# A decode step in bursts: V pages on 128 partitions, weights picked by small matmuls

## The chip, the cores and the metric

The kernel runs on one core of a Trainium2 chip. The metric is the device time of one launch in microseconds. TensorE (PE) does the matmuls, with its weight loads shown apart (PEld); VectorE (DVE), ScalarE (ACT) and GpSimd (POOL) work on elements, and SyncE (SP) issues most of the DMAs. Each engine runs its own instructions strictly in their order and waits at an instruction until the semaphores named in it stand high enough.

## The reference

One layer of a decoder on 1024 prompt tokens and on 8 sequences with 8 new tokens each. Two branches share one normalised input: softmax attention with forget gates (FoX, 8 heads of 64) and gated linear attention (GLA, 4 heads), merged by gates.

```
z = rmsnorm(x) @ w_in                       # 1024 -> 7.2k columns, for 1088 tokens
FoX prompt:  softmax(q k^T + c_q - c_k, causal) v
FoX sample:  k_past = cache_k[page_table]; v_past = cache_v[page_table]   # 32 pages of 128 rows per sequence
             softmax([q k_past^T + c_q - c_past, q k_new^T + ...]) [v_past, v_new]
GLA:         o = causal(q_in k_in^T) v + q_in S ;  S = decay * S + k^T v   # chunks of 64
y = x + (sigmoid(ma) * (fox_out @ w_up_a) + sigmoid(mb) * (gla_out @ w_up_b)) @ w_out
```

The change is in the FoX sample part alone. It reads 8 x 32 pages of K and as many of V, each of 128 rows by 512 floats (256 KB).

## The kernel before, in words

The program has three phases: the FoX prompt phase (to about 455 us), a phase in which GLA, the projections and the cached attention of the samples are interleaved (to about 1275 us), and the merge. The change touches the middle one.

In it, the projections stream through PE as parts `z` of 6 matmuls of 128 rows by 384 or 320 columns (`project`, L289). The cached attention goes by sequence `s` (8 of them) and set `g` (8 sets of 4 pages). For each set there are these steps:

- `kt`: DVE transposes K pages in blocks of 32x32, two pages at a time (L1671);
- `sc`: PE multiplies the pages with the queries in tiles of 128 rows by 32 columns (L1924). After every second set DVE adds the bias from `sc_in` to the scores (L1688, semaphore `s_add`);
- `pt`: PE turns the exponentials so that rows become columns (L1943) in PSUM bank 3, and ACT copies them to `p_t` (L1506);
- `pv`: PE multiplies `p_t` with the V pages (L1958) into bank 6.

Once per sequence, after its last `sc`, come `new` (scores with the new keys, L1934, which waits for `s_add` of the last set), `soft` (DVE: the smallest value over rows and across partitions, L1705 to L1700), `exp` (ACT: ten exponentials, L1538), and for the next sequence `qbd` and `ql` (PE lifts the queries to all partitions, L1904; ACT writes `q_row`).

Bank 3 is shared by `ql`, `pt`, `pn` and `od`. `wait_bank` holds each of them on PE until the one before it in the list has been copied out: by ACT for `ql`, `pt` and `pn`, by DVE for `od`.

`decode_steps` writes the order of these steps with a cost each, and `schedule` deals the GLA and projection steps between them by cost: a step with a cost lets that much other work in behind it, a step with cost 0 is followed at once by the next. The same list drives every engine: each engine walks through it and issues its own part of each step. So the place of a step in the list sets its place on PE, ACT, DVE, SP and POOL alike.

SP loads pages ahead: after `sc` of a set four K pages, after `pv` four V pages. K pages lie in a ring of 10, V pages in two halves of 4 (each page on 32 partitions, 4 rows a partition).

Of the kernel before, what the change touches and what calls it, by code (L numbers as in the profile page):

```python
# [23 lines left out]
P = 128  # L24
# [1236 lines left out]
def build_gla(block, ins, outs, scratch, gates, sem, sb, psum, bank, cc, vv, epsb, stream, os_fm, q_s, k_s, newb, glr):  # L1261
# [6 lines left out]
    NK, SLOTS = 10, 5  # L1268
    with ExitStack() as ctx:
# [27 lines left out]
        v_page = sb(ctx, "v_page", [P, 2, 4, FW])  # L1297
# [6 lines left out]
        p_t = sb(ctx, "p_t", [P, 2, 2 * P + 24])  # L1304
        pn_t = sb(ctx, "pn_t", [NSAMP + TS, 2, NHP, TS])[NSAMP:NSAMP + TS]
# [20 lines left out]
        v_in_page = [sem(f"v_landed{r}") for r in range(2)]  # L1326
# [66 lines left out]
        def _(sp):  # L1393
# [36 lines left out]
            for a in range(8):  # L1430
                load_v(a)
# [3 lines left out]
            for r in range(2):  # L1435
                sp.wait_ge(v_in_page[r], 64 * NB * SETS // 2)
# [61 lines left out]
        def _(act):  # L1498
# [6 lines left out]
            def copied(out, in_):  # L1505
                return A(out, in_, ACT.Copy)  # L1506
# [33 lines left out]
            def pn(s):  # L1540
# [3 lines left out]
                copied(pn_t, rows32[:, :, :, 0:TS]).then_inc(lift_act, 1)  # L1544
# [110 lines left out]
        def _(dve):  # L1655
# [65 lines left out]
            def od(s):  # L1721
                wait_lifted(dve, "od", s)
                for half in range(2):
                    src = diag(lift_bank("od", s)[rows[half], 0:], 32, NHP)
# [169 lines left out]
        def _(pe):  # L1894
# [13 lines left out]
            def sstep(s, n):  # L1908
# [8 lines left out]
                for pair in range(2):  # L1917
                    slot = (4 * (s * SETS + n) + 2 * pair) % NK
                    col = n % 2 * P + pair * HD
                    for e in range(2):  # L1920
                        for f in range(2):
                            for hp in range(NHP):
                                b = 4 * hp + 2 * e + f
                                m = MM(bank[4 + e][32 * hp:32 * hp + 32, col:col + HD].rearrange("p (g t) -> p g t", g=2), q_row[:, b, :],  # L1924
                                       k_page[:, slot:slot + 2, 32 * b:32 * b + 32], start=(f == 0), stop=(f == 1))
# [11 lines left out]
            def pstep(s, g):  # L1937
# [3 lines left out]
                for e in range(2):  # L1941
                    c0 = e * 256 + g % 2 * P
                    m = pe.transpose(lift_bank("pt", s, g)[:, e * P:(e + 1) * P], sc[:, (s * SP + g // 2) % SLOTS, c0:c0 + P], cc("ident"))  # L1943
                m.then_inc(lifted, 1)

            def vstep(s, g):
# [4 lines left out]
                pe.wait_ge(v_in_page[g % 2], 64 * ((s * SETS + g) // 2 + 1))  # L1951
                stream.pass_waits(pe)
                for tb in range(4):
                    for e in range(2):
# [540 lines left out]
```

## Time and profile before

| | us |
|---|---|
| median of 3 runs (1592.14 to 1604.89) | 1593.81 |
| the profiled execution | 1588.89 |
| its span, first to last instruction | 1587.2 |
| PE busy | 1447.4 |
| DVE, ACT, POOL busy | 726.3, 565.3, 528.7 |
| granted TensorE clock, mean over the span | 0.972 |

The profile is of the execution that took 1588.89 us, so 1.7 us lie outside its span. Times in the rows are from the start of the span. A row of a timeline has the start, the time taken, engine, line, operation, tiles and count, and in brackets the idle time before it with what ended it. A group of matmuls that overlap is shown as one row; its time runs to the modelled end of the last one, so the cost of a block is read from its start to the start of the next row. An fp32 matmul shows as two MATMUL instructions, and each of these has a weight load (LDWEIGHTS) of its own.

### The profile page before, as it was taken

To read this page: it belongs to the slowest core of one execution; us is meant where nothing else is said; L and a number is where in the kernel's file an instruction comes from. 1 tells how busy PE (TensorE), PEld (TensorE's weight loads), DVE (VectorE), ACT (ScalarE), POOL (GpSimd) and SP (SyncE) were. 2 spreads that over 40 slices of the span, in tenths; PEclk is the share of its full clock that TensorE was granted. 3 is DMA by queue.
4 is the path that set the end of the run, shared out by engine and by line. 5 is a ranking of instruction groups with operands and counts; after the bars stand their busy time and mean duration, and the time that the engine had idled before them with its cause. 6 is when DMAs were issued, how large, how long until landed. Compare 5 with 4: busy or idle time off the path is not lost. (4 is left out here: it accounts for less than half of the span.)

```text
span 1587.2 us, 43486 instructions
## 1 busy us (share of the span) xinstructions
PE 1447.4 (91%) x16281; PEld 1226.6 (77%) x16281; DVE 726.3 (46%) x1578; ACT 565.3 (36%) x1311; POOL 528.7 (33%) x953
## 2 busy tenths in 40 slices
PE   5999898989978897999989999889998899999998
PEld 5878777777767876788877888768876798888876
DVE  4344353543636555655546545655554223333221
ACT  6343444444532334323443334423334353111100
POOL 4444434440047135344353534454251122111000
PEclk9989999999989999999999999989999999999999
DMA  5131301222238688899997999879985764321521
GB/s 173 32 85 34 85 24 54 72 58 68 55 114 212 189 233 216 225 238 235 239 248 206 263 244 243 219 217 244 231 198 158 224 249 139 108 101 62 167 92 60
DMA packets 153411, 250.51 MB, mean 158 GB/s; under 512 B 45897, under 2 KB 58826, under 8 KB 152690
## 3 DMA queue, kind: packets, MB, share of 16 engines
q1 hardware_dynamic: 121618, 215.68, 49.8%
q0 software_dynamic: 31584, 32.04, 7.3%
q8 instruction: 131, 2.15, 0.6%
q14 instruction: 78, 0.64, 0.1%
HBM read 217.37 MB, written 30.22 MB: 156 GB/s over the span
## 5 line engine op out<-in xcount | busy, mean ns | idle before, releaser
L289 PE MATMUL psum<-h_hi,w_hi 128*128 128x384 f32 (+1 forms) x1344 | 491.0, 365 | 13.8 <-DVE q_fm L915 3.5
L289 PE MATMUL psum<-h_hi,w_lo 128*128 128x384 f32 (+1 forms) x1344 | 446.9, 332 | 0.0
L289 PE MATMUL psum<-h_lo,w_hi 128*128 128x384 f32 (+1 forms) x1344 | 446.4, 332 | 0.0
L1457 POOL DMA_DIRECT2D sc<-tmp_bias x512 | 278.3, 549 | 256.7 <-PE psum L1943 252.6
L289 PEld LDWEIGHTS psum<-h_hi,w_hi 128*128 128x128 f32 x1344 | 258.3, 192 | 67.1 <-issue 48.0
L289 PEld LDWEIGHTS psum<-h_lo,w_hi 128*128 128x128 f32 x1344 | 259.4, 193 | 2.7 <-issue 0.5
L289 PEld LDWEIGHTS psum<-h_hi,w_lo 128*128 128x128 f32 x1344 | 257.9, 192 | 0.0
L678 POOL DMA_DIRECT2D lfp<-in_cache_logf x256 | 124.1, 485 | 176.1 <-issue 176.1
L1671 DVE STREAM_TRANSPOSE k_page<-k_page 128x1024 f32<-128x1024 f32 x128 | 156.1, 1232 | 28.8 <-DMA k_page<-in_cache_k 27.8
L264 DVE TENSOR_TENSOR w_lo<-w_raw,w_hi 128x1024 fp32r<-128x1024 f32 x63 | 76.8, 1219 | 110.6 <-ACT w_hi L259 110.5
L259 ACT ACTIVATE w_hi<-w_raw 128x1024 fp32r<-128x1024 f32 x63 | 66.1, 1049 | 69.3 <-DMA w_raw<-in_w_tiles 37.9
L1958 PE MATMUL psum<-v_page,p_t 128*32 128x64 f32 x4096 | 75.2, 227 | 9.8 <-issue 9.6
L1958 PEld LDWEIGHTS psum<-v_page,p_t 128*32 128x32 f32 x4096 | 63.9, 114 | 24.3 <-issue 23.9
L1924 PEld LDWEIGHTS psum<-k_page,q_row 128*32 128x32 f32 x4096 | 64.8, 116 | 22.6 <-issue 22.2
L1924 PE MATMUL psum<-k_page,q_row 128*32 128x64 f32 x4096 | 75.5, 229 | 5.5 <-issue 5.4
L2376 PE MATMUL psum<-o_hi,w_hi 128*128 128x384 f32 (+1 forms) x192 | 69.1, 360 | 0.0
L2368 PE MATMUL psum<-fox_o,up_a 128*128 128x384 f32 (+1 forms) x192 | 62.5, 468 | 0.4 <-issue 0.4
L2376 PE MATMUL psum<-o_hi,w_lo 128*128 128x384 f32 (+1 forms) x192 | 62.6, 326 | 0.0
L2376 PE MATMUL psum<-o_lo,w_hi 128*128 128x384 f32 (+1 forms) x192 | 62.6, 326 | 0.0
L813 ACT ACTIVATE prob<-prob,nmin 128x128 f32<-128x128 f32 (+7 forms) x64 | 49.5, 773 | 36.1 <-DVE nmin L955 36.1
L2291 ACT ACTIVATE h_hi<-g_pair 128x384 fp32r<-128x384 f32 (+1 forms) x24 | 12.1, 505 | 133.2 <-DVE g_pair L2325 133.2
L124 ACT ACTIVATE sig<-sig 128x384 f32<-128x384 f32 (+1 forms) x54 | 27.2, 504 | 90.2 <-DVE sig L130 90.2
(259 smaller groups left out, 2142.4 us busy)
## 6 DMA issues: line engine op xcount, KB each, us to landing
k_page<-in_cache_k SPq DMA_DIRECT2D x256, 256.0 KB, 3.8
v_page<-in_cache_v SPq DMA_DIRECT2D x256, 256.0 KB, 4.9
w_raw<-in_w_tiles SPq DMA_DIRECT2D x63, 512.0 KB, 5.6
g_pair<-tmp_gates SPq DMA_DIRECT2D x16, 544.0 KB, 4.6
sc<-tmp_bias POOLq DMA_DIRECT2D x512, 16.0 KB, 4.4
tmp_ogla<-gate POOLq DMA_DIRECT2D x4, 1088.0 KB, 6.8
g_pair<-tmp_ogla SPq DMA_DIRECT2D x8, 544.0 KB, 7.3
x_in<-in_x_prompt SPq DMA_DIRECT2D x8, 512.0 KB, 6.1
```

Of the source, the lines that this page charges most:

```text
L124: inc(act.activation(g, g, ACT.Exp), "g_sig")
L259: act.activation(self.hi[:, k % 2], self.raw[:], ACT.Copy).then_inc(self.hi_set, 1)
L264: dve.tensor_tensor(self.lo[:, k % 2], self.raw[:], self.hi[:, k % 2].bitcast(F32), ALU.subtract).then_inc(self.lo_set, 1)
L289: m = pe.matmul(out, wt[:, s, k, :], h[:, k, t0:t0 + w], start=(k == 0 and a == 0), stop=(k == KT_ - 1 and a == 2))
L678: pool.dma_start(lfp[a % P:a % P + 1, a // P, :], ins["cache_logf"][ds(page, 1)] .rearrange("o p h -> o (p h)")).then_inc(lf_in[a // P], 16)
L813: inc(act.activation(p, p, ACT.Exp, bias=nmin[:, t % 2, hh:hh + 1], scale=-1.0, accum_out=den[:, t % 2, hh:hh + 1]), "exp_set")
L1457: pool.dma_start(dst, src.unsqueeze(0).to_broadcast([TS, 2, 256])).then_inc(sc_in[j % SLOTS], 16)
L1671: inc(dve.transpose(both, both), "kt_set")
L1924: m = MM(bank[4 + e][32 * hp:32 * hp + 32, col:col + HD].rearrange("p (g t) -> p g t", g=2), q_row[:, b, :], k_page[:, slot:slot + 2, 32 * ...
L1958: m = MM(bank[6][32 * hp:32 * hp + 32, e * HD:(e + 1) * HD], p_t[:, g % 2, col:col + 32], v_page[:, g % 2, tb, h * HD:(h + 1) * HD], start ...
L2368: m = pe.matmul(bank[2 + c][:, 0:w], up_a[:, j % 2, k, :], fox_o[:, k, t0:t0 + w], start=(k == 0), stop=(k == NA - 1))
L2376: m = pe.matmul(bank[5 + c][:, 0:w], wt[:, s, k, :], v[:, k, t0:t0 + w], start=(k == 0 and a == 0), stop=(k == NBR - 1 and a == 2))
```

## The change

- `sc` of a set is 16 matmuls of 128 columns (four pages at once), where it was 32 of 64.
- A V page lies on all 128 partitions, one row a partition; the ring is 6 pages (it was 8). `pv` of a set is 16 matmuls of 128 columns, where it was 32 of 64; each computes both heads of a pair, and `od` reads the wanted half.
- `pt` no longer transposes: 32 matmuls of 32 columns multiply the exponentials with picked columns of the identity.
- The K ring is 12 pages (it was 10). `pnv` is 4 matmuls instead of 8.
- `decode_steps` puts `sc`, `pv` and `pt` directly behind each other, and the whole cost of the three stands at the last. At the head of a stage the burst is `sc`, `new`, `soft`, `exp`, `vn_load`, `pv`, `pt` of the sequence before, `qbd`, `ql`. In this list `pt` of the sequence before now stands behind `exp`; before it stood ahead of `sc` and of `exp`.

```diff
@@ decode_steps
-            if m == 0:
-                if has_b:
-                    out.append((("pt", b, NPG // 4 - 1), 0.25))
-                if has_a:
-                    out += [(("sc", a, NPG // 4 - 1), 1.0), (("new", a), 0.2), (("soft", a), 0), (("exp", a), 0), (("vn_load", a), 0)]
-                if has_k and s >= 1:
-                    out += [(("qbd", s), 0), (("ql", s), 0.3)]
-            else:
-                if has_k:
-                    out.append((("sc", s, m - 1), 1.0))
-                if has_a:
-                    out.append((("pt", a, m - 1), 0.25))
+            burst = []
+            if m == 0 and has_a:
+                burst += [(("sc", a, NPG // 4 - 1), 1.0), (("new", a), 0.2), (("soft", a), 0), (("exp", a), 0), (("vn_load", a), 0)]
+            if m and has_k:
+                burst.append((("sc", s, m - 1), 1.0))
+            if m <= 1 and has_b:
+                burst.append((("pv", b, NPG // 4 - 2 + m), 1.1))
+            if m >= 2 and has_a:
+                burst.append((("pv", a, m - 2), 1.1))
+            if m == 0 and has_b:
+                burst.append((("pt", b, NPG // 4 - 1), 0.25))
+            if m and has_a:
+                burst.append((("pt", a, m - 1), 0.25))
+            if m == 0 and has_k and s >= 1:
+                burst += [(("qbd", s), 0), (("ql", s), 0.3)]
+            cost = sum(c for _, c in burst)
+            out += [(step, cost if k == len(burst) - 1 else 0) for k, (step, _) in enumerate(burst)]
...
-            if m <= 1 and has_b:
-                out.append((("pv", b, NPG // 4 - 2 + m), 1.1))
-            if m >= 2 and has_a:
-                out.append((("pv", a, m - 2), 1.1))
@@ build_gla
-    NK, SLOTS = 10, 5
+    NK, NV, SLOTS = 12, 6, 5
-        v_page = sb(ctx, "v_page", [P, 2, 4, FW])
+        v_page = sb(ctx, "v_page", [P, NV, FW])
@@ SP
-                    part, g = slice(a % 4 * 32, a % 4 * 32 + 32), a // 4 % 2
-                    sp.dma_start(v_page[part, g], page("cache_v", a).rearrange("o (b i) c -> (o i) b c", b=4)).then_inc(v_in_page[g], 16)
+                    slot = a % NV
+                    sp.dma_start(v_page[:, slot, :], page("cache_v", a).rearrange("o p c -> (o p) c")).then_inc(v_in_page[slot // 2], 16)
-                a = 4 * (s * SETS + g) + 8
+                a = 4 * (s * SETS + g) + NV
@@ PE, sc
-                for pair in range(2):
-                    slot = (4 * (s * SETS + n) + 2 * pair) % NK
-                    col = n % 2 * P + pair * HD
...
-                                       k_page[:, slot:slot + 2, 32 * b:32 * b + 32], start=(f == 0), stop=(f == 1))
+                slot, col = 4 * (s * SETS + n) % NK, n % 2 * P
...
+                                   k_page[:, slot:slot + 4, 32 * b:32 * b + 32], start=(f == 0), stop=(f == 1))
@@ PE, pt
-                for e in range(2):
-                    c0 = e * 256 + g % 2 * P
-                    m = pe.transpose(lift_bank("pt", s, g)[:, e * P:(e + 1) * P], sc[:, (s * SP + g // 2) % SLOTS, c0:c0 + P], cc("ident"))
+                picks = cc("ident").rearrange("p (h b q) -> p b h q", h=NHP, q=TS)
+                for x in range(4):
+                    for e in range(2):
+                        c0 = e * 256 + g % 2 * P + 32 * x
+                        for tb in range(4):
+                            dst = lift_bank("pt", s, g)[32 * tb:32 * tb + 32, x * HD:(x + 1) * HD].rearrange("p (h e q) -> p e h q", e=2, q=TS)
+                            m = MM(dst[:, e], sc[:, (s * SP + g // 2) % SLOTS, c0:c0 + 32], picks[:, tb], start=True, stop=True)
@@ PE, pv
-                pe.wait_ge(v_in_page[g % 2], 64 * ((s * SETS + g) // 2 + 1))
+                for pair in range(2 * (s * SETS + g), 2 * (s * SETS + g) + 2):
+                    pe.wait_ge(v_in_page[pair % (NV // 2)], 32 * (pair // (NV // 2) + 1))
...
+                for x in range(4):
+                    slot = (4 * (s * SETS + g) + x) % NV
+                    for hp in range(NHP):
+                        col = HD * x + 2 * TS * hp
+                        m = MM(bank[6][32 * hp:32 * hp + 32, 0:P], p_t[:, g % 2, col:col + 32], v_page[:, slot, hp * P:(hp + 1) * P],
+                               start=(g == 0 and x == 0), stop=(g == SETS - 1 and x == 3))
```

How this moves instructions shows at the head of a stage. On PE before, around the end of the scores of sequence 1 (L1924 is `sc`, L1934 `new`, L1904 `ql`, L1958 `pv`; the `pt` that precedes this `pv` stands far above these rows):

```order
2180 L289 MATMUL psum<-h_hi,w_lo 128x320
2181 L2028 MATMUL psum<-q_in,k_in 128x128
2182 L1934 MATMUL psum<-kn,q_bd 32x8 x8
2183 L1904 MATMUL psum<-q_s,con 32x32 x16
2184 L289 MATMUL psum<-h_hi,w_hi 128x384
```

Between L1924 (row 2167) and these rows stand two parts `z` and small GLA steps. The same place on PE now (L1923 is `sc`, L1933 `new`, L1961 `pv`, L1946 `pt` by picking, L1905 `ql`):

```order
2163 L289 MATMUL psum<-h_hi,w_lo 128x320
2164 L1923 MATMUL psum<-k_page,q_row 32x128 x16
2165 L1933 MATMUL psum<-kn,q_bd 32x8 x8
2166 L1961 MATMUL psum<-v_page,p_t 32x128 x16
2167 L1946 MATMUL psum<-con,sc 32x4x8 x32
2168 L1905 MATMUL psum<-q_s,con 32x32 x16
2169 L2043 MATMUL psum<-gv_tok,con 128x256
```

Nothing stands between `sc` and `new` any more, nor between `pt` and `ql`. On ACT before, at the end of the scores of sequence 2 (L1538 the exponentials, L1506 the copies), the copy of `pt` stands ahead of the exponentials:

```order
476 L1506 ACTIVATE p_t<-psum 128x256
477 L1584 ACTIVATE kdec<-kdec 128x1088
478 L1506 ACTIVATE p_t<-psum 128x256
479 L259 ACTIVATE w_hi<-w_raw 128x1024
480 L1538 ACTIVATE sc,parts<-sc,smst 128x256 x8
481 L1538 ACTIVATE sc_new,parts<-sc_new,smst 128x8 x2
482 L1506 ACTIVATE q_bd<-q_s 64x4x8 x2
483 L1506 ACTIVATE kn<-k_s 128x32
484 L1506 ACTIVATE q_row<-psum 32x16x8 x4
```

And now (L1539, L1507):

```order
476 L1585 ACTIVATE kdec<-kdec 128x1088
477 L1539 ACTIVATE sc,parts<-sc,smst 128x256 x8
478 L1539 ACTIVATE sc_new,parts<-sc_new,smst 128x8 x2
479 L1507 ACTIVATE p_t<-psum 128x256
480 L1507 ACTIVATE q_bd<-q_s 64x4x8 x2
481 L1507 ACTIVATE kn<-k_s 128x32
482 L1507 ACTIVATE q_row<-psum 32x16x8 x4
```

The copy of the last `pt` of the sequence before has moved behind the ten exponentials.

## Rows read from the trace of the kernel before

**Rows 1.** Page, busy time of PE, its share and instructions.
```profile
PE 1447.4 (91%) x16281; PEld 1226.6 (77%) x16281; DVE 726.3 (46%) x1578; ACT 565.3 (36%) x1311; POOL 528.7 (33%) x953
```

**Rows 2.** Timeline of PE, a block of `sc` (L1924) between projections.
```profile
752.88 0.33 PE L289 MATMUL psum<-h_lo,w_hi 128*128 128x384 f32 x1
753.05 0.34 PE L289 MATMUL psum<-h_hi,w_lo 128*128 128x384 f32 x1
753.32 1.10 PE L1924 MATMUL psum<-k_page,q_row 128*32 128x64 f32 x64
754.35 0.41 PE L289 MATMUL psum<-h_hi,w_hi 128*128 128x320 f32 x1
```

**Rows 3.** Timeline of PE, a `pt` (L1943) between projections.
```profile
766.36 0.38 PE L1943 MATMUL psum<-con,sc 128*128 128x128 f32 x2
766.49 0.42 PE L289 MATMUL psum<-h_hi,w_hi 128*128 128x384 f32 x1
766.75 0.34 PE L289 MATMUL psum<-h_lo,w_hi 128*128 128x384 f32 x1
```

**Rows 4.** Timeline of PE, a block of 16 matmuls of 256 columns.
```profile
651.73 1.07 PE L2073 MATMUL psum<-s,q_sp 128*32 128x256 f32 x16
```

**Rows 5.** Timeline of PE, two blocks of `ql` (L1904) and what follows.
```profile
531.49 0.46 PE L1904 MATMUL psum<-q_s,con 128*32 128x32 f32 x32
531.88 0.44 PE L289 MATMUL psum<-h_hi,w_hi 128*128 128x384 f32 x1
...
811.76 0.46 PE L1904 MATMUL psum<-q_s,con 128*32 128x32 f32 x32
812.03 0.77 PE L1958 MATMUL psum<-v_page,p_t 128*32 128x64 f32 x39
815.58 0.91 PE L1958 MATMUL psum<-v_page,p_t 128*32 128x64 f32 x25 [2.78 <-issue]
```

**Rows 6.** Timeline of PE, `new` (L1934) of sequence 0 and the last `sc` of sequence 2.
```profile
530.00 0.31 PE L1934 MATMUL psum<-kn,q_bd 128*32 128x8 f32 x16 [0.87 <-DVE sc_new L1688]
...
718.31 1.10 PE L1924 MATMUL psum<-k_page,q_row 128*32 128x64 f32 x64
```

**Rows 7.** Timeline of DVE after it: `s_add`, first operation of `soft`.
```profile
719.62 0.42 DVE L1688 CUSTOM_DVE_ANT_0 sc<-psum,sc 128x256 f32<-128x256 f32 x1 [2.32 <-PE psum L1924]
...
722.82 0.17 DVE L1705 SCALAR_TENSOR_TENSOR sc_new<-psum,newb 128x16 f32<-128x16 f32 x1
```

**Rows 8.** Timeline of ACT there: copy of `pt`, first and last of the exponentials.
```profile
718.42 0.38 ACT L1506 ACTIVATE p_t<-psum 128x256 f32<-128x256 f32 x1 [4.59 <-PE psum L1943]
...
724.29 0.51 ACT L1538 ACTIVATE sc<-sc,smst 128x256 f32<-128x256 f32 x1 [2.65 <-DVE smst L1700]
...
728.73 0.19 ACT L1538 ACTIVATION_READ_ACCUMULATOR sc_new<-sc_new,smst 128x1 f32 x1
```

**Rows 9.** Timeline of PE, a long wait for ACT.
```profile
491.91 0.39 PE L2005 MATMUL psum<-con,k_in 128*64 128x128 f32 x1 [5.11 <-ACT gv_tok L1506]
```

**Rows 10.** Windows around it: stretch, length, busy times, PEclk, DMA share, GB/s.
```profile
490.00:495.00 5.00, 3.09 (x68) 2.72 (x69) 3.79 (x6) 2.30 (x4) 5.00 (x10) 0.55 0.59 160
495.00:500.00 5.00, 5.00 (x27) 4.75 (x25) 2.45 (x7) 0.00 (x0) 5.00 (x11) 0.76 0.65 190
```

**Rows 11.** Waits: who waited for whom, us in total, times, longest.
```profile
PE psum L2053 <- DVE o_n L1849: 14.7, 14, 3.4
...
DVE k_page L1671 <- DMA k_page<-in_cache_k: 27.8, 17, 8.0
```

**Rows 12.** Timeline of SP, page loads of one set.
```profile
755.18 3.67 SPq L1404 DMA_DIRECT2D k_page<-in_cache_k  x4
759.64 3.61 SPq L1410 DMA_DIRECT2D v_page<-in_cache_v  x4
```

**Rows 13.** Page loads: count, KB each, median us from issue to landing.
```profile
v_page<-in_cache_v SPq DMA_DIRECT2D x256, 256.0 KB, 4.9
```

**Rows 14.** Instructions of L1958 (`pv`), with their first and last start.
```profile
L1958 PE MATMUL psum<-v_page,p_t x4096: 216/219/317, 550.4 to 1265.8; 128*32 128x64 f32 x196
```

More of the change, by code:

```diff
@@ L1325, in build_gla @@
         k_in_page = [sem(f"k_landed{r}") for r in range(NK // 2)]
-        v_in_page = [sem(f"v_landed{r}") for r in range(2)]
+        v_in_page = [sem(f"v_landed{r}") for r in range(NV // 2)]
         sc_in = [sem(f"sc_in{r}") for r in range(SLOTS)]
@@ L1429, in _ @@
                 load_k(a)
-            for a in range(8):
+            for a in range(NV):
                 load_v(a)
@@ L1434, in _ @@
                 sp.wait_ge(k_in_page[r], 32 * len(range(r, NB * NPG // 2, NK // 2)))
-            for r in range(2):
-                sp.wait_ge(v_in_page[r], 64 * NB * SETS // 2)
+            for r in range(NV // 2):
+                sp.wait_ge(v_in_page[r], 32 * len(range(r, NB * NPG // 2, NV // 2)))
         @block.gpsimd
@@ L1723, in od @@
                 for half in range(2):
-                    src = diag(lift_bank("od", s)[rows[half], 0:], 32, NHP)
+                    src = diag(lift_bank("od", s)[rows[half], half * TS:], 32, NHP)
                     dst = os_fm[rows[half], :, s * TS:(s + 1) * TS]
@@ L1916, in sstep @@
                 stream.pass_waits(pe)
[L1917 to L1925 removed]
+                slot, col = 4 * (s * SETS + n) % NK, n % 2 * P
+                for e in range(2):
+                    for f in range(2):
+                        for hp in range(NHP):
+                            b = 4 * hp + 2 * e + f
+                            m = MM(bank[4 + e][32 * hp:32 * hp + 32, col:col + P].rearrange("p (g t) -> p g t", g=4), q_row[:, b, :],
+                                   k_page[:, slot:slot + 4, 32 * b:32 * b + 32], start=(f == 0), stop=(f == 1))
                 inc(m, "sc_mm")
@@ L1950, in vstep @@
                     W(pe, "u_set", s, 0)
-                pe.wait_ge(v_in_page[g % 2], 64 * ((s * SETS + g) // 2 + 1))
+                for pair in range(2 * (s * SETS + g), 2 * (s * SETS + g) + 2):
+                    pe.wait_ge(v_in_page[pair % (NV // 2)], 32 * (pair // (NV // 2) + 1))
                 stream.pass_waits(pe)
-                for tb in range(4):
-                    for e in range(2):
-                        for hp in range(NHP):
-                            col = e * P + 32 * hp + TS * tb
-                            h = 2 * hp + e
-                            m = MM(bank[6][32 * hp:32 * hp + 32, e * HD:(e + 1) * HD], p_t[:, g % 2, col:col + 32], v_page[:, g % 2, tb, h * HD:(h + 1) * HD],
-                                   start=(g == 0 and tb == 0 and e == 0), stop=(g == SETS - 1 and tb == 3 and e == 1), skip_group_check=True)
+                for x in range(4):
+                    slot = (4 * (s * SETS + g) + x) % NV
+                    for hp in range(NHP):
+                        col = HD * x + 2 * TS * hp
+                        m = MM(bank[6][32 * hp:32 * hp + 32, 0:P], p_t[:, g % 2, col:col + 32], v_page[:, slot, hp * P:(hp + 1) * P],
+                               start=(g == 0 and x == 0), stop=(g == SETS - 1 and x == 3))
                 inc(m, "pv")
@@ L1974, in pnv @@
                 stream.pass_waits(pe)
-                for e in range(2):
-                    for hp in range(NHP):
-                        h = 2 * hp + e
-                        m = MM(bank[6][32 * hp:32 * hp + TS, e * HD:(e + 1) * HD], pn_t[:, e, hp, :], vn_raw[:, h * HD:(h + 1) * HD],
-                               start=False, stop=False, skip_group_check=True)
+                for hp in range(NHP):
+                    m = MM(bank[6][32 * hp:32 * hp + 2 * TS, 0:P], pn_t[:, hp].rearrange("p e q -> p (e q)"), vn_raw[:, hp * P:(hp + 1) * P],
+                           start=False, stop=False, skip_group_check=True)
                 inc(m, "pvn")
```

8 lines of the change are left out of this document (4 added, 4 removed).

## The prediction, on record before the changed kernel ran

> **What bounds the kernel now.** I read the page first, then the windows of the middle phase, the timeline of PE, the waits, and last DVE, ACT and SP where a burst will touch them. PE is busy for 91% of the span [rows 1] and no other engine for half of it, so the kernel ends when PE has done its stream. A change moves the time in two ways only: by what it makes PE do, and by where it makes PE wait, since nothing behind a waiting instruction runs. The sum is made against the profiled execution, 1588.9 us; it lies 4.9 us under the median of the runs shown.
>
> **PE work of a set.** The projections start every 0.17 us. A block of `sc` takes 1.03 us to the start of the next row, and the row before it is followed 0.27 us later, 0.10 more than the pace [rows 2]. Behind a small block the first projection is followed after 0.26 us, 0.09 too late [rows 3]. So `sc` costs 1.22 us, `pv`, with as many instructions of the same shape, as much, and `pt` 0.13 + 0.09 = 0.22 [rows 3]: 2.66 us a set.
>
> The new `sc` and `pv` stream as many columns in half the matmuls. The nearest rows on both sides are 64 instructions of 64 columns (1.10 us busy, [rows 2]) and 16 of 256 (1.07 us, [rows 4]): the columns set the time and the instructions do not. Halving them gains nothing worth more than 0.03 us. The new `pt` is 64 instructions with 32 columns. Its nearest row is `ql`, 32 such instructions: 0.27 us when a block of the same shape follows, 0.39 when a projection does [rows 5]. Hence 0.54 us for the picking, and 0.12 us for the drain that blocks of one shape do not pay between them. A burst is 0.10 + 0.89 + 0.89 + 0.54 + 0.12 + 0.09 = 2.63 us, against 2.66. Over 64 sets that is -2 us. `new` and `ql` join the burst and lose their own edges, about 0.3 us each, 15 of them: -4. `pnv` halves: -1. **PE work: -7 us.** Bounds of the picking: from 0.54 us up to the pace of today's blocks of 64 columns (64 instructions in 0.9 us without drain, [rows 2]), which would add 23 us; I take the low end because its row has the same shape.
>
> On the same point the Trainium skill (TensorE: Matmul & The Clock Gate, section on what follows Wait — 56ns, not 53.3ns?) says that matmuls never start closer than about 25 ns, however few columns they have. By it the picking would take 1.6 us a set and the kernel some 68 us more. This trace differs: `ql` starts 32 of them in 0.27 us.
>
> **New wait, `new` on DVE.** `new` waits until DVE has added the bias to the last scores. DVE starts 1.31 us after the block of `sc` started [rows 6, 7] and needs two operations of 0.42 us: 2.15 us after the start of `sc`, while PE is through the block after 0.9 to 1.0. Before, two parts `z` filled this; now nothing does. 1.1 us, 8 times, less the 0.87 us that one of them waited already [rows 6]: **+8 us.** Queued behind it are `pv`, `pt` and all projections.
>
> **New wait, `ql` on ACT.** This is the large one. `ql` needs bank 3, so it waits until ACT has copied the `pt` just ahead of it. That copy now stands behind the ten exponentials of the other sequence. They begin 1.47 us after the first operation of `soft` [rows 7, 8] and end 4.63 us later; the copy takes 0.38 [rows 8]. `new` itself runs 0.31 us [rows 6], with the signal to DVE some 0.4 us, so the bank is free 6.9 us after `new` starts. PE has `new`, `pv` and `pt` to do meanwhile, 1.6 us. It stands 5.3 us. This comes where a sequence ends, one before it has a last `pt` and one behind it a `ql`: stages 2 to 7, 6 times: **+32 us.** Before, that copy was ahead of the exponentials on ACT, and no `ql` waited for it. What cannot hide it: the next projection is behind `ql` on PE.
>
> **What the clock adds.** The one wait of this length in the middle phase, 5.11 us [rows 9], goes with a granted clock of 0.55 and 0.76 in two stretches of 5 us [rows 10], that is with time at 1.2 instead of 2.4 GHz. Of the PE time in them, about 3.09 x 0.45 + 5 x 0.24 = 2.6 us is lost. Six such waits: **+16 us.** In the Trainium skill (same page, section Part 1: The HAM clock gate) the clock is halved after idling and given back after sustained work; the rows agree.
>
> **What comes back.** While PE stands, ACT, DVE and the DMAs catch up. Today PE waits 14.7 us for the norm of the GLA outputs, up to 3.4 us at a time [rows 11], the longest right after a set of exponentials, and some of these waits have their own stretch at half clock. I take **-14 us** for waits and clock together, between 0 and -30. Against that, GLA steps that leaned on a single `pt` or `pv` between them for cover now find it in one place: **+3 us**. The K ring of 12 removes most of DVE's 27.8 us of waits [rows 11]. DVE is busy less than half the time, so I cost it at nothing.
>
> **V pages.** With a ring of 6, two of the four pages of the next `pv` are asked for only after this `pv`. SP first issues the K pages of the burst (3.67 us), then V pages at 0.9 us each [rows 12]. The second starts 1.1 + 3.7 + 0.9 = 5.7 us after the burst does and lands 4.9 us later [rows 13], at 10.6. Bursts come every (1265.8 - 550.4) / 63 = 11.4 us on average [rows 14], some sooner, and the next `pv` starts 0.9 us into its burst, at 12.3 or before. There is little slack for a late landing. Lower bound 0, upper 25 us; I take 0.15 us a set, **+9 us**. In the last stage, without K loads, bursts are closer and the queue empty.
>
> **Instruction supply.** In the middle of a block that followed `ql`, PE stood 2.78 us for no semaphore [rows 5]. The row names no engine, and nothing in a block waits for data, so I read it as instructions that came late, after `ql` and `pv` had used them up fast. A burst is 256 instructions, weight loads included, in 2.3 us, so this can come more often. Several such waits will fall into the `ql` waits, which hide them. **+3 us**, between -8 and +15. The Trainium skill (Runtime: NRT & Kernel Launch, section Instruction fetch mechanics) has the fetch hidden by the pace of dispatch; the wait in rows 5 says that here it is not always.
>
> **Sum:** -7 + 8 + 32 + 16 - 14 + 3 + 9 + 3 = +50 us. From the profiled execution 1639 us, from the median 1644; I write 1642.
>
> **Rivals.**
> - *Bursts starve.* The `ql` waits come as computed, and V pages are late at half of the bursts (+25 instead of +9), or the picking runs at the pace of wider blocks (+23). For: little slack in the page loads, and half of all landings take longer than the median. Against: a late page delays its own next burst, and the row for the picking has its shape. About 1589 + 50 + 16 + 15 = 1670, up to 1695. Chance 0.17. The 25 ns of the page cited above is in its tail: 1707, chance 0.02 of these.
> - *The waits are traded one for one.* `ql` waits, but its 5.3 us stand in for waits that PE has today behind every set of exponentials, and the clock does not fall more often than now: +32 + 8 - 7 - 30 + 3 = +6, about 1598. Chance 0.11.
> - *Faster.* The place is again the head of a stage. If the copy of `pt` were not late, because the exponentials had started before PE reaches `pt`, `ql` would wait a microsecond instead of 5.3. It would need the chain of `soft` to be over within the 1.6 us of `pv` and `pt`; it decides below 3 us of wait, where the -7 of PE work and the returned waits win: 1589 - 7 + 8 + 6 (six waits of a microsecond) - 14 - 5 (time at half clock that is not there any more) = 1577. Against it stands that 6.9 us is a chain of dependent operations which does not shorten. Chance 0.07.
>
> My forecast keeps 0.65. A measurement of this kernel can tell about 1% from no change. Slower by over 1% (above 1610): forecast and starvation, 0.82. Within 1%: 0.11. Faster: 0.07. The range takes the forecast with its bounds and part of both neighbours: 1608 to 1674.
>
> **What the new profile would show.** `ql` on PE with an idle time of 4.5 to 6 us before it, released by ACT's copy `p_t`, six times, and a granted clock under 0.8 behind it. `new` with about 1.1 us for DVE L1688. A picking block of 64 instructions in about 0.54 us, `sc` and `pv` in 0.9 each. DVE's waits for K pages nearly gone; some `pv` waiting for V pages. I am wrong if `ql` has no wait, if the clock stays up behind it, or if the picking takes 0.9 us or more.

## The result, and the profile after

The change makes the kernel slower: 1654.82 us (median of 4 runs, 1654.3 to 1657.13) against 1594.47 us for the kernel before beside it (4 runs, 1592.14 to 1604.89), a ratio of 1.0368 with a 95% interval of 1.0322 to 1.0415. The profiled execution took 1654.74 us with a span of 1653.1, where the one before had a span of 1587.2: 66 us more.

From the page of the changed kernel: busy time of PE, the queue that brings its instructions, the groups of `pv` (L1961) and `sc` (L1923) with the idle time ahead of them after the bar, and the page loads with their median us to landing.

```profile
PE 1463.2 (89%) x16089; PEld 1252.7 (76%) x16089; DVE 727.8 (44%) x1578; ACT 567.7 (34%) x1311; POOL 530.5 (32%) x953
...
q8 instruction: 130, 2.13, 0.5%
...
L1961 PE MATMUL psum<-v_page,p_t 128*32 128x128 f32 x2048 | 70.3, 278 | 12.8 <-DMA v_page<-in_cache_v 10.9
...
L1923 PE MATMUL psum<-k_page,q_row 128*32 128x128 f32 x2048 | 70.0, 278 | 1.2 <-issue 1.1
...
k_page<-in_cache_k SPq DMA_DIRECT2D x256, 256.0 KB, 3.4
v_page<-in_cache_v SPq DMA_DIRECT2D x256, 256.0 KB, 3.3
```

PE is busy 16 us longer, and its share fell from 91% [rows 1] to 89%: most of the loss is time in which it stands. The V pages land in 3.3 us where they took 4.9 [rows 13], so their new layout is cheaper to move: in all runs below, 3.3 or 3.4 us with the new layout and 4.5 to 4.7 with the old. `pv` waits for them all the same.

The waits of PE in the changed kernel (who waited for whom, us in total, times, longest). L2054 is the norm of the GLA outputs, L2053 before.

```profile
PE psum L1905 <- ACT p_t L1507: 28.7, 6, 4.9
PE psum L2054 <- DVE o_n L1850: 20.2, 18, 2.7
...
PE psum L1961 <- DMA v_page<-in_cache_v: 10.9, 10, 3.3
PE psum L1933 <- DVE sc_new L1689: 9.7, 8, 1.4
...
PE psum L1946 <- issue: 7.1, 9, 1.2
```

`ql` (L1905) waits six times for ACT's copy, and nowhere did it wait for ACT before. `new` (L1933) waits eight times, the V pages ten. The norm, which stood at 14.7 us [rows 11], now stands at 20.2: it gave nothing back. On DVE the waits for K pages went from 27.8 us [rows 11] to this:

```profile
DVE k_page L1672 <- DMA k_page<-in_cache_k: 5.2, 4, 2.2
```

One head of a stage shows the mechanism. The timeline of PE (start, duration, tile; in brackets the idle time ahead and what ended it), at the place of [rows 6] before:

```profile
717.56 0.31 PE L289 MATMUL psum<-h_hi,w_lo 128*128 128x320 f32 x1
717.80 1.08 PE L1923 MATMUL psum<-k_page,q_row 128*32 128x128 f32 x32
720.01 0.31 PE L1933 MATMUL psum<-kn,q_bd 128*32 128x8 f32 x16 [1.13 <-DVE sc_new L1689]
720.47 1.08 PE L1961 MATMUL psum<-v_page,p_t 128*32 128x128 f32 x32
721.34 0.79 PE L1946 MATMUL psum<-con,sc 128*32 128x32 f32 x64
726.88 0.69 PE L1905 MATMUL psum<-q_s,con 128*32 128x32 f32 x32 [4.76 <-ACT p_t L1507]
727.50 0.64 PE L289 MATMUL psum<-h_hi,w_hi 128*128 128x320 f32 x1
```

The timeline of ACT beside it, first and last of the exponentials and then the copy (before: [rows 8]):

```profile
721.86 0.51 ACT L1539 ACTIVATE sc<-sc,smst 128x256 f32<-128x256 f32 x1 [6.96 <-DVE smst L1701]
...
726.28 0.19 ACT L1539 ACTIVATION_READ_ACCUMULATOR sc_new<-sc_new,smst 128x1 f32 x1
726.38 0.36 ACT L1507 ACTIVATE p_t<-psum 128x256 f32<-128x256 f32 x1
```

The picking ended at 722.1, yet its copy started at 726.38, behind ten exponentials of the other sequence; `ql` followed it. The windows around it (length, busy times, granted clock, DMA share, GB/s):

```profile
720.00:725.00 5.00, 1.97 (x112) 1.81 (x112) 1.01 (x8) 3.14 (x13) 2.58 (x5) 1.00 0.80 234
725.00:730.00 5.00, 3.12 (x41) 3.08 (x42) 0.49 (x1) 3.83 (x17) 5.00 (x10) 0.50 0.86 267
730.00:735.00 5.00, 5.00 (x26) 5.00 (x25) 1.40 (x3) 0.63 (x1) 1.15 (x3) 0.82 0.47 139
```

Behind the wait the granted clock is 0.50 and then 0.82. The record of the granted clock has a stretch at 1.2 GHz around the end of each of the six `ql` waits, 34 us in all. In the body of a stage a burst runs as one piece:

```profile
784.10 0.34 PE L289 MATMUL psum<-h_hi,w_lo 128*128 128x384 f32 x1
784.37 1.08 PE L1923 MATMUL psum<-k_page,q_row 128*32 128x128 f32 x32
785.26 1.06 PE L1961 MATMUL psum<-v_page,p_t 128*32 128x128 f32 x32
786.14 0.77 PE L1946 MATMUL psum<-con,sc 128*32 128x32 f32 x64
786.84 0.70 PE L2043 MATMUL psum<-gv_tok,con 128*128 128x256 f32 x2
```

Its steps take 0.89, 0.88 and 0.70 us to the start of the next.

**Where the 66 us are.** I cut the middle phase (first `ql` to the first matmul of the output's `up_a`) out of the PE records of every profile and summed, for each matmul, the time up to the next start: what its own duration covers is *occupied*, the rest *idle*. Outside this phase the two kernels differ by under 3 us. The columns are us; "half clock" is how long the granted clock stood at 1.2 GHz. A profile is of one execution, which can lie up to 10 us from the median of its kernel (`e3_pt_ahead`: 1646.9 against 1637.61; `e9_wide_sc`: 1601.95 against 1611.57).

| kernel | phase | idle | occupied | half clock |
|---|---|---|---|---|
| before | 862.0 | 71.0 | 791.0 | 62.9 |
| after | 927.1 | 120.1 | 807.0 | 77.0 |
| e1_old_order | 889.4 | 70.6 | 818.7 | 52.9 |
| e2_burst_only | 950.6 | 146.8 | 803.8 | 142.6 |
| e3_pt_ahead | 918.8 | 108.1 | 810.7 | 97.4 |
| e4_k8_v10 | 937.7 | 123.3 | 814.4 | 98.4 |
| e5_transposes | 902.5 | 118.9 | 783.6 | 97.3 |
| e6_pairs | 895.0 | 86.1 | 808.9 | 52.8 |
| e9_wide_sc | 880.0 | 92.0 | 788.0 | 56.4 |
| e10_old_head | 902.9 | 100.0 | 802.9 | 64.4 |
| e11_old_head_narrow | 917.4 | 124.4 | 792.9 | 104.3 |
| e12_ql_apart_2 | 857.3 | 70.1 | 787.1 | 52.8 |

The phase grew by 65 us: 49 idle and 16 occupied. The waits for ACT and DVE at the heads (28.7 and 8.8), for V pages (10.9) and the longer ones of the norm (5.5) add up to 54. The experiments take this apart.

### The profile page after: what moved, and what is told of

It is laid out like the page before. It is cut to its first block, busy times and chain, and to the rows that moved or that the text cites. A ratio compares the mean times of both kernels' runs of the same rounds, so it can differ in the third digit from the quotient of the medians.

```text
span 1653.1 us, 43160 instructions
## 1 busy us (share of the span) xinstructions
PE 1463.2 (89%) x16089; PEld 1252.7 (76%) x16089; DVE 727.8 (44%) x1578; ACT 567.7 (34%) x1311; POOL 530.5 (32%) x953
## 4 chain that ended last, share of the span: by engine, by line
PE 47%; DMA 5%; DVE 5%; issue 5%; ACT 5%; SPq 4%; POOL 0%; DVEq 0%; ACTq 0%
PE psum L289 19%; PE psum L2377 6%; PE psum L2369 4%; PE psum L1923 3%; PE psum L1961 3%; DMA w_raw<-in_w_tiles 3%; PE psum L2407 3%; DMA v_page<-in_cache_v 2%; SPq L1399 2%; PE psum L1946 2%; ACT sc L1539 1%; PE psum L2036 1%; PE psum L2043 1%; PE psum L2046 1%; SPq L1405 1%
## 5 line engine op out<-in xcount | busy, mean ns | idle before, releaser
L1507 ACT ACTIVATE p_t<-psum 128x256 f32<-128x256 f32 x64 | 24.4, 381 | 216.5 <-PE psum L1946 216.5
L1961 PE MATMUL psum<-v_page,p_t 128*32 128x128 f32 x2048 | 70.3, 278 | 12.8 <-DMA v_page<-in_cache_v 10.9
L1961 PEld LDWEIGHTS psum<-v_page,p_t 128*32 128x32 f32 x2048 | 57.1, 111 | 18.6 <-issue 17.9
L1923 PE MATMUL psum<-k_page,q_row 128*32 128x128 f32 x2048 | 70.0, 278 | 1.2 <-issue 1.1
L1489 POOL DMA_DIRECT2D tmp_gates<-sig x30 | 16.8, 559 | 167.7 <-ACT sig L124 167.6
L1923 PEld LDWEIGHTS psum<-k_page,q_row 128*32 128x32 f32 x2048 | 52.6, 110 | 17.7 <-issue 17.1
```

What stands on the lines that cost most here:

```text
L1923: m = MM(bank[4 + e][32 * hp:32 * hp + 32, col:col + P].rearrange("p (g t) -> p g t", g=4), q_row[:, b, :], k_page[:, slot:slot + 4, 32 * ...
L1961: m = MM(bank[6][32 * hp:32 * hp + 32, 0:P], p_t[:, g % 2, col:col + 32], v_page[:, slot, hp * P:(hp + 1) * P], start=(g == 0 and x == 0), ...
```

## Experiments

### The order or the instructions: e1_old_order, e2_burst_only

`e1_old_order` is the changed kernel with `decode_steps` as before; `e2_burst_only` is the kernel before with the new `decode_steps` and nothing else.

```diff
# e1_old_order
-            burst = []
...
+            if m == 0:
+                if has_b:
+                    out.append((("pt", b, NPG // 4 - 1), 0.25))
...
# e2_burst_only: the same edit the other way, on the kernel before
```

> The changed kernel with the order of steps of the kernel before (decode_steps as it was), all else as changed: wide blocks, picking, V ring of 6, K ring of 12. Theory A (the order costs waits, 28.7 us at ql, 8.8 at new, some at half clock, and in return saves the edges of blocks, since picking costs 0.70 us behind another small block but 0.70 + 0.10 + 0.09 alone, against 0.22 for the transposes): waits of ql on ACT 0, of new under 2 us, and 64 x (0.89 - 0.22) = +43 us of PE work against the kernel before; time 1630 to 1645. Rival B (the order is the whole loss, the other edits are free): 1594 to 1602. Rival C (the order is innocent, the loss lies in picking and rings): 1650 or more.

> The kernel before with the new order of steps alone (decode_steps as changed); narrow blocks, transposes, V ring of 8 and K ring of 10 as before. Theory A: ql waits 5 to 6 us on ACT six times (about 34 us, a little longer than in the changed kernel because the transposes cover less), new about 9 us, half clock as in the changed kernel (+7 us), and bursts save about 0.4 us of edges a set, 27 us: 1594 + 34 + 9 + 7 + 5 - 27, about 1622. Rival B (the order is the whole loss): 1650 to 1658. Rival C (the order is innocent): 1565 to 1594.

Measured: `e1_old_order` 1616.17 us (1609.03 to 1616.48, 4 runs), 1.0104 of the kernel before (1.0032 to 1.0175). `e2_burst_only` 1678.42 us (1672.0 to 1683.61, 4 runs), 1.0519 (1.0447 to 1.0592). So the bursts cost 39 us by the medians (2.6% by the ratios) on the new instructions and 5.2% on the old ones, and the new instructions alone cost 1.0%. In the table the instructions add 28 us of occupied time and no idle time; the order takes 12 of these back and adds 50 idle. The lower clock hides part of this: projections start every 0.17 us, and every 0.32 at 1.2 GHz (`e2_burst_only`, behind the stop shown below). If what ran at 1.2 GHz is counted at half its time, an estimate, the instructions add 34 us and the order takes back 24.

Both expectations missed. `e1_old_order` is faster than the 1630 to 1645 of theory A and in neither rival's range: 43 us of PE work had been expected. `e2_burst_only` is slower than all three.

That `e2_burst_only` loses more than the whole change was not in the prediction. The waits of its PE (L1959 is `pv`, L1935 `new`):

```profile
PE psum L1905 <- ACT p_t L1507: 31.3, 6, 5.2
PE psum L1959 <- issue: 30.7, 14, 4.1
...
PE psum L1935 <- DVE sc_new L1689: 14.1, 8, 4.2
```

And its timeline at one of the 14:

```profile
694.15 1.10 PE L1925 MATMUL psum<-k_page,q_row 128*32 128x64 f32 x64
695.07 0.50 PE L1959 MATMUL psum<-v_page,p_t 128*32 128x64 f32 x19
699.27 1.16 PE L1959 MATMUL psum<-v_page,p_t 128*32 128x64 f32 x45 [3.70 <-issue]
700.36 0.69 PE L1944 MATMUL psum<-con,sc 128*128 128x128 f32 x2
700.70 0.67 PE L289 MATMUL psum<-h_hi,w_hi 128*128 128x384 f32 x1
```

PE stops after 19 of 64 matmuls of one block, for no semaphore, 3.70 us long, and the rows behind it are stretched (0.67 for the projection behind `pt`, which takes 0.42 in [rows 3]). I counted PE's weight loads, matmuls and waits from the start of the program: every such stop inside a block lies at number 193 or 194 of a group of 256, and the page of this kernel has 131 packets and 2.15 MB for the queue of instructions, 16 KB each, for some 33,500 of PE's, about 256 a packet. The trace has the landing of each of these packets too: at every stop at this number PE goes on 1.28 to 1.72 us after one has landed, and where it does not stop, a matmul at this number starts no sooner than 1.40 us after. So a stop is PE arriving at a block of instructions that has not come yet. Stops inside blocks in the middle phase, number and us from the start of the last matmul to the start of the next:

```
before 4, 8.7    after 6, 7.3     e1 2, 2.2     e2 11, 31.2
e3 9, 15.1       e4 9, 12.1       e5 1, 1.1     e6 0
e9 0             e10 5, 6.1       e11 12, 31.2  e12 1, 2.4
```

The old `sc` and `pv` of one burst are 256 instructions with their weight loads in about 2 us. The Trainium skill (Runtime: NRT & Kernel Launch, section Instruction fetch mechanics) has these blocks of 256 too and calls the cost of crossing into the next mostly hidden; here it is hidden in nearly all of some 130 crossings, and the 11 of this run that stop PE inside a block all lie in the `pv` of a burst.

### The waits at the head: e3_pt_ahead, e10_old_head

`e3_pt_ahead` puts `pv` and `pt` ahead of `new`, so that they cover DVE's scores and the copy of `pt` is ahead of the exponentials again. `e10_old_head` keeps the bursts in the body of a stage but gives its head the separate steps of before.

```diff
# e3_pt_ahead: the burst of a head is sc, pv, pt, new, soft, exp, vn_load, qbd, ql
-                burst += [(("sc", a, NPG // 4 - 1), 1.0), (("new", a), 0.2), (("soft", a), 0), (("exp", a), 0), (("vn_load", a), 0)]
+                burst.append((("sc", a, NPG // 4 - 1), 1.0))
...
+            if m == 0 and has_a:
+                burst += [(("new", a), 0.2), (("soft", a), 0), (("exp", a), 0), (("vn_load", a), 0)]
# e10_old_head: at m == 0
+            if m == 0 and has_b:
+                out.append((("pt", b, NPG // 4 - 1), 0.25))
+            if m == 0 and has_a:
+                out += [(("sc", a, NPG // 4 - 1), 1.0), (("new", a), 0.2), (("soft", a), 0), (("exp", a), 0), (("vn_load", a), 0)]
+            if m == 0 and has_k and s >= 1:
+                out += [(("qbd", s), 0), (("ql", s), 0.3)]
```

> The changed kernel; only at the head of a stage the order is sc, pv, pt and then new, soft, exp, vn_load, qbd, ql. The copy of pt is ahead of the exponentials on ACT, and pv and pt cover DVE's bias additions. Theory A: the waits of ql on ACT (28.7 us) and of new on DVE (9.7) go, and with them part of the half clock (7 to 14 us); the exponentials start 1.6 us later relative to sc, which may come back as waits of the first sc of the next sequence (up to 8 us): 1654 - 28.7 - 9.7 - 7 + 3, about 1612, between 1604 and 1620. Rival (the waits were only standing in for others, ACT being late with q_row and with the GLA norms): 1635 to 1650, with longer waits at sc and at the GLA transposes.

> The changed kernel with bursts everywhere but at the heads of the 8 stages, where pt, sc, new, exp, ql and pv stand apart as in the kernel before. With pt and pv ahead of new (1638 us) the waits of ql and new were gone, but PE waited 28 us instead of 20 for the GLA norms, since nothing was left to cover the exponentials on ACT. Theory K (the loss of the order sits at the heads, in what covers the exponentials): idle time of PE in the middle phase falls from 120 us to 80, time 1605 to 1616, no worse than the old order everywhere (1616). Rival L (the loss sits in the bursts themselves, everywhere): 1630 to 1640.

Measured: `e3_pt_ahead` 1637.61 us (1635.07 to 1646.9, 6 runs), 1.0244 (1.0175 to 1.0313); `e10_old_head` 1630.55 us (1624.93 to 1634.64, 4 runs), 1.0225 (1.0178 to 1.0273). The waits of PE in `e3_pt_ahead` (L1907 is `ql`, L2056 the norm, L1963 `pv`):

```profile
PE psum L2056 <- DVE o_n L1852: 28.3, 19, 5.7
...
PE psum L1907 <- issue: 15.2, 4, 9.0
...
PE psum L1963 <- DMA v_page<-in_cache_v: 12.9, 12, 3.5
...
PE psum L1935 <- DVE sc_new L1691: 3.1, 1, 3.1
```

The 28.7 us of `ql` on ACT are gone (of the 15.2 on "issue", 9.0 stand ahead of the first `ql` in every run), and the 9.7 of `new` are 3.1. Of these 35 us the median got 17 back, and the idle time of the profiled execution fell by 12: the norm waits 8 more, and instructions come late for 8 more inside blocks. This profile also has 20 us more at the lower clock, but that is not typical of the kernel: it is of the longest of six executions, with a mean granted clock of 0.961, and the other five had 0.966 to 0.971, as the changed kernel (0.968, 0.969). So a wait here does stand in for others, by about half, and the time lies in the rival's range. `e10_old_head` says what the heads are worth in all: 24 us of the 39 that the order costs. The other 14 (1630.55 against 1616.17) come from bursts in the body, where no `ql` waits for ACT; its idle time is 29 us above that of `e1_old_order`. The 80 us of idle time that theory K expected are 100, and 1630.55 us lies at the edge of rival L: the loss sits in both places, the larger part at the heads.

### The same bursts with the old instructions: e11_old_head_narrow

The order of `e10_old_head` on the kernel before.

```diff
# on the kernel before: decode_steps of e10_old_head
```

> The kernel before (blocks of 64 columns, transposes, V ring of 8) with the same order as the run beside it: bursts everywhere but at the heads. A burst then has sc and pv of 128 instructions each, weight loads included, in 1.8 us. Theory G (late instructions): PE stands in the middle of pv for 20 us or more, as it did for 30.7 us with bursts at the heads too, with half clock behind it, and this eats the 27 us of edges saved: 1600 to 1620. Rival M (those gaps came from the heads, not from the count of instructions): under 5 us of such gaps, 1565 to 1585.

Measured: 1642.83 us (1640.25 to 1647.52, 4 runs), 1.0303 (1.0258 to 1.0349). Its PE waits show the late instructions again, without any `ql` wait:

```profile
PE psum L1959 <- issue: 31.1, 14, 4.6
PE psum L2054 <- DVE o_n L1850: 23.4, 18, 6.7
```

Late instructions came as theory G said, but they cost far more than its 1600 to 1620. It is 12 us slower than `e10_old_head` although its PE is occupied 10 us less. The difference is in the stops inside blocks: 31.2 us with the old instructions, 6.1 with the new, and behind them the clock stands at 1.2 GHz for 40 us more. The wide `sc` and `pv` of one burst are 128 instructions with their weight loads, where the narrow ones are 256; the picking behind them brings 128 back. So a burst as a whole has as many as before. That it stops less is measured; why is not settled.

### The V pages: e4_k8_v10

The changed kernel with rings of 8 K pages and 10 V pages in the same memory.

```diff
-    NK, NV, SLOTS = 12, 6, 5
+    NK, NV, SLOTS = 8, 10, 5
```

> The changed kernel with a K ring of 8 and a V ring of 10 pages (12 and 6 in the changed one, the same space). Theory A: the waits of pv for V pages (10.9 us, 10 times) go, those of DVE for K pages come back (20 to 40 us) without a wait of PE behind them: 1654 - 11, 1640 to 1648. Rival D (V pages are not on the path, what pv does not wait for is waited for elsewhere): 1651 to 1658. Rival E (with 8 pages K is late for sc): above 1660 with PE waiting at sc.

Measured: 1656.63 us (1652.46 to 1661.87, 4 runs), 1.0363 (1.0291 to 1.0435), as the changed kernel and as rival D said. No wait of PE for V pages is left (`pv` idle 1.2 us instead of 12.8). What stands in the list instead:

```profile
PE psum L1905 <- ACT p_t L1507: 29.4, 6, 4.9
...
PE psum L1933 <- DVE sc_new L1689: 12.7, 8, 3.8
PE psum L1946 <- issue: 11.2, 11, 1.9
```

The 11 us were not to be had by themselves: idle time did not fall (123.3 us, was 120.1). Part of this may be the smaller K ring, for which DVE now waits 31.4 us instead of 5.2; with K and V rings both large this was not tried, so the V pages' own price stays open between 0 and 11 us.

### The picking: e5_transposes

The changed kernel with `pt` as two transposes, as before. The V pages stay on 128 partitions, so the output of the sample attention is not the reference's; the instructions and waits around it are.

```diff
-                picks = cc("ident").rearrange("p (h b q) -> p b h q", h=NHP, q=TS)
-                for x in range(4):
...
+                for e in range(2):
+                    c0 = e * 256 + g % 2 * P
+                    m = pe.transpose(lift_bank("pt", s, g)[:, e * P:(e + 1) * P], sc[:, (s * SP + g // 2) % SLOTS, c0:c0 + P], cc("ident"))
```

> The changed kernel with pt as two transposes of 128 columns instead of 32 picking matmuls of 32; the columns of p_t then stand in another order than pv wants, so the sample attention is not the reference's. It prices picking inside a burst: 0.70 us to the next row now, against 0.13. Theory A: 64 x 0.57 = -36 us of PE work, the burst is 132 instructions instead of 256, so the gaps in the middle of pt blocks (7.1 us) and some half clock go, while ql waits for ACT half a microsecond longer (+3): 1655 - 36 - 7 + 3, about 1615 (1605 to 1622). Rival (PE is not the bound in a burst, DVE, ACT and DMA set the distance of the bursts): 1640 to 1655.

Measured: 1632.59 us (1626.36 to 1637.11, 4 runs), 1.024 (1.0193 to 1.0287), 22 us below the changed kernel, and 23 us less occupied time, between the ranges of theory and rival. Its PE timeline at one burst (L1942 is `pt`):

```profile
789.53 1.08 PE L1957 MATMUL psum<-v_page,p_t 128*32 128x128 f32 x32 [0.42 <-DMA v_page<-in_cache_v]
790.54 0.44 PE L1942 MATMUL psum<-con,sc 128*128 128x128 f32 x2
790.82 0.60 PE L2039 MATMUL psum<-gv_tok,con 128*128 128x256 f32 x2
```

The transposes take 0.28 us to the next start where the picking takes 0.70: 0.42 x 64 = 27 us. The picking is the price of the V layout, paid on PE, the engine that has no time to spare.

### Pairs instead of bursts: e6_pairs

The changed kernel's instructions, `pv` directly behind `sc`, `pt` apart, heads as before.

```diff
# on e1_old_order
+                pv = [("pv", b, NPG // 4 - 1)] if m == 1 and has_b else [("pv", a, m - 2)] if m >= 2 and has_a else []
...
+                if pv:
+                    out.append((pv[0], 2.1 if has_k else 1.1))
```

> The changed kernel's instructions and rings, in the order of the kernel before, except that pv follows sc directly (a burst of 128 instructions, weight loads included, in 1.8 us) and pt stands apart; the head of a stage as before. Against the same instructions in the old order (1616 us): theory A says two edges and a drain less a set, 64 x 0.3 = -19 us, of which V pages that are asked for late and the GLA norms take back 5 to 10: 1600 to 1610. Rival F (any burst leaves GLA, ACT and DVE without cover and costs more waits than its edges are worth): 1616 to 1630, with more idle time at the GLA steps.

Measured: 1622.75 us (1621.17 to 1635.62, 4 runs), 1.0199 (1.0149 to 1.0249), no better than `e1_old_order`, as rival F said. The pairing saves 10 us of occupied time and adds 15 us idle, of which 10 are for V pages (13.3 us in its list of waits, 3.1 in that of `e1_old_order`): here, joining blocks of one shape took away more cover than it saved edges.

### Wide scores alone: e9_wide_sc

The kernel before with `sc` as 16 matmuls of 128 columns, which needs a K ring of 8.

```diff
-    NK, SLOTS = 10, 5
+    NK, SLOTS = 8, 5
...
-                for pair in range(2):
...
+                slot, col = 4 * (s * SETS + n) % NK, n % 2 * P
```

> The kernel before with sc alone changed: 16 matmuls of 128 columns instead of 32 of 64, and a K ring of 8 instead of 10 (a set of four pages has to lie together). Theory A: the columns set the time of a block, so PE work is the same within 2 us; 64 instructions fewer a set make late instructions rarer (of about 10 us half goes); K pages are loaded half a set later, DVE waits 40 to 60 us for them, without PE: 1588 to 1596 against 1594 to 1599. Rival I (the number of matmuls sets the time): 64 x 0.4 = -25 us, 1570. Rival J (a K ring of 8 is too short, sc waits): above 1610.

Measured: 1611.57 us (1601.77 to 1614.79, 6 runs), 1.0098 (1.006 to 1.0136). `sc` is occupied 68.6 us instead of 71.3 and no block stops in its middle, but DVE waits for K pages nearly three times as long as the 27.8 us of [rows 11]:

```profile
DVE k_page L1671 <- DMA k_page<-in_cache_k: 78.3, 48, 6.3
```

PE's waits for DVE grew by 23 us with it (for the norm, `con`, `k_in` and `new`: 45.8 us in this profile, 22.5 before). The time is in the range of rival J, though `sc` itself does not wait for pages. I read this as the ring of 8 and not the shape deciding the run. It is not shown: wide scores on the old kernel with a larger ring were not tried, and the four executions of 1609 to 1615 us also had a lower mean granted clock (0.967, 0.968) than the two of 1602 (0.973, 0.977).

### Fewer late instructions: e7_ql_apart and e12_ql_apart_2

The stop in [rows 5] came where `ql` and `pv` stand together. In both runs the planner's cost of `ql` goes up, so that projections stand between them; nothing else changes.

```diff
-                    out += [(("qbd", s), 0), (("ql", s), 0.3)]
+                    out += [(("qbd", s), 0), (("ql", s), 1.5)]
```

> The kernel before with one number changed: the cost of ql in the list is 1.5 instead of 0.3, so a part of projection or a GLA step comes between ql and the next pv. In the kernel before PE stands four times in the middle of a pv behind ql (3.1, 1.1, 2.8 and 1.2 us). Theory G (these are instructions that come late, because new, ql and pv use up 256 of them in little time): they go, and 1 to 3 us of half clock with them: 1584 to 1590 against 1594 to 1599. Rival H (pv waits there for data or for its own tile mode): the gaps stay, at whatever distance ql stands: no difference.

> The kernel before with the cost of ql 1.5 instead of 0.3, a second time, for a profile from an undisturbed execution and a second interval (the first was 0.9929, 0.9901 to 0.9957). Theory G: 1583 to 1590, no gap over 1 us in the middle of a pv right behind ql. Rival H: the first result was chance, within 0.3% of the kernel before.

Measured: 1585.46 us (1573.47 to 1599.65, 12 runs), 0.9929 (0.9901 to 0.9957), and again 1584.43 us (1580.07 to 1594.85, 10 runs), 0.9937 (0.991 to 0.9964). This is 0.6 to 0.7% faster than the kernel before, as expected. The timeline of PE in `e12_ql_apart_2` at the place of [rows 5]:

```profile
810.87 0.46 PE L1904 MATMUL psum<-q_s,con 128*32 128x32 f32 x32
811.26 0.44 PE L289 MATMUL psum<-h_hi,w_hi 128*128 128x384 f32 x1
811.54 0.34 PE L289 MATMUL psum<-h_lo,w_hi 128*128 128x384 f32 x1
...
813.78 0.54 PE L1958 MATMUL psum<-v_page,p_t 128*32 128x64 f32 x24
816.46 0.77 PE L1958 MATMUL psum<-v_page,p_t 128*32 128x64 f32 x40 [2.14 <-issue]
```

and its waits for `pv`, 9.6 us in 6 times before:

```profile
PE psum L1958 <- issue: 4.2, 2, 2.1
```

The stop did not go away: it is 2.14 us where it was 2.78, at number 193 again, in a `pv` that now starts 2.9 us after `ql` and not 0.3. In this profile the stops inside blocks fell from 8.7 to 2.4 us and the time at half clock by 10 us, but idle time as a whole fell by 0.9 us only. In all, PE stands 7.8 us at numbers 193 and 194 in the kernel before, 4.4 in this profile and 8.9 in that of `e7_ql_apart`, the same kernel. That the gain is real is shown twice; that it comes from late instructions is not shown.

## Why the prediction was right

The forecast was 1642 us in a range of 1608 to 1674, slower, by the waits at the heads of the stages. The time was 1654.82, the sign and the main mechanism were right, and the sum was 13 us short. Step by step:

- **`ql` on ACT, +32: right.** 28.7 us, 6 times, the longest 4.9 where I had 5.3. The copy stood behind the ten exponentials as computed.
- **`new` on DVE, +8: right.** 9.7 us in 8 times against 0.9 before, so +8.8.
- **V pages, +9: right as a wait, not shown as a price.** 10.9 us, 10 times. `e4_k8_v10` removed them and gained nothing.
- **Clock, +16: right at the waits.** The windows behind a `ql` wait (0.50, 0.82) look like [rows 10], and the six waits have 34 us at half clock, at most 17 us lost. Over the phase the time at half clock grew by 14 us only, at most 7 us lost, because 20 us of such stretches went away at other places: the wait of 5.11 us in [rows 9] is 1.4 us now.
- **What comes back, -14: wrong in its waits.** I had the norm wait less once PE stands elsewhere; it waits 5.5 us more. The part that did come back is the clock's, at most 10 us. The two terms together were to be +2 and came to at most 7, plus 5.5 for the norm where cover was taken away (I had +3 for that).
- **PE work, -7: wrong, and the largest miss.** The burst itself was well priced: 0.89, 0.88, 0.70 and an edge of 0.10 and 0.09 make 2.66 us where I had 2.63. The picking's 0.70 fits 0.54 + 0.12. But occupied time rose by 16 us, or by 10 if what ran at half clock is counted at half. Split by tiles and counted so, `sc` is 4 us less, `pv` 11 less and the picking 32 more, +17 for the blocks where the sum has 0.25 a set, +16. What failed is the edges. The sum saves 0.28 us of them a set, 18 us, which should have left the rows of the projections; those fell by 5. And `new` and `ql`, which were to save 4 us, take 1 more. `e1_old_order` and the changed kernel split the occupied time: +28 for the instructions, -12 for the order (+34 and -24 with the clock counted out). I had taken the edges of three separate blocks as saved in full, while the small GLA steps that had stood between them now have edges of their own. That last reason is argued, not shown by a run.
- **Instruction supply, +3: near.** The stops inside blocks came to 7.3 us against 8.7 before. The mechanism, read from the single row of 2.78 us in [rows 5], is real: with narrow blocks it costs 31 us in `e2_burst_only` and `e11_old_head_narrow`. The cause that I gave for that row, `ql` and `pv` using instructions up fast, is not borne out: with projections between the two the stop was 2.14 us.

Of the rivals, "bursts starve" did not come: the page waits are 10.9 us, not 25, and the picking has its pace. "Traded one for one" holds by half, which `e3_pt_ahead` shows: 35 us of waits removed, 17 gained. "Faster" would have needed a `ql` wait under 3 us. The sign does not rest on luck; that the time fell inside the range does rest in part on its width of 66 us, since PE work was 17 us off.

What stays open: why the new burst stops PE so much less than the old one, with as many instructions; what made `e12_ql_apart_2` faster; how the 14 us that bursts in the body cost divide between V pages, norm waits and late instructions (all three are longer in `e10_old_head`), and what the copy of `pt` ahead of the exponentials would bring with the rest of the head left as changed, which was not tried.

## What to carry to other kernels

Where one engine is nearly full and its order is written out, work that stands apart is cover for what it feeds: putting it together saves edges (12 us here, about 24 without the lower clock) and opens the waits that it covered (50 us). When steps move at a phase boundary, follow each result one engine further: the expensive part was not on PE but a copy that fell behind ten exponentials on ACT. A wait that is removed need not pay back its length while others are close behind it: here it was half in `e3_pt_ahead` and nothing in `e4_k8_v10`. So price a fix by a run and not by the list of waits.

## What the hardware showed that I had not expected

- PE stops at blocks of 256 of its own instructions when the next has not come: 0.5 to 4.6 us at a time, always at number 193 or 194 of a block, up to 31 us in all, and it goes on 1.3 to 1.7 us after the packet has landed (`e2_burst_only`). Two blocks of 64 narrow matmuls in a row gave 11 such stops in 64 bursts.
- 4096 columns take about the same time in both shapes with a block in tiles of 128 x 32 behind them: 64 x 64 in 0.92 us (`e2_burst_only`), 32 x 128 in 0.89. With a full-array matmul behind, 64 x 64 took 1.03 us [rows 2], and 64 matmuls of 32 columns, half as many columns, 0.70, two thirds of that time.
- A V page on 128 partitions landed in 3.3 or 3.4 us (median of each run), the same 256 KB on 32 partitions in 4.5 to 4.9.
